# Merge-gate slots as seven products, output blocks normalised by ScalarE, transposes in another order, the sorted list loaded ahead of pair 1

## The chip, the cores and the metric

The kernel runs on one core of a Trainium2 chip. The engines of the core are called by their names in the profile: PE (TensorE), DVE (VectorE), ACT (ScalarE), POOL (GpSimd) and SP (SyncE, which here only issues transfers). The metric is the time of one execution in microseconds (us) on the device. It is read as the median of several runs. A separate profiled execution gives the trace; its span runs from the first to the last instruction.

## The reference, cut to what matters

Two trunk layers of a decoder serve 256 prompt tokens and 8 x 4 sample tokens (288 tokens in all), with D = 1024. The part around the change is the token mixing of each layer, and the entry to its experts:

```
z = h @ w_in                       # columns u, v, q, k, vr, gr, ga, gb
...
y, r_new = retention(q, k, vr, r0, chunk)      # 4 heads, value width 512
y = head_groupnorm(y).reshape(B, T, R_V_WIDTH) # (y - mean) * rsqrt(var + EPS), by head
b = silu(gr) * y
merged = sigmoid(ga) * (a @ w_a_out) + sigmoid(gb) * (b @ w_b_out)
return merged @ w_o, r_new, v_rows
...
# channel mixing: top-1 of 4 groups, top-2 of its 8 experts, 32 experts in all
```

## The kernel before

The program is written out by hand. `layer_steps(l)` lists the steps of a layer as pairs (kind, i); every engine walks through the same list and does its own share of each step, in order. What an engine does first is therefore set by the list, and an instruction that waits holds up all that stands behind it on its engine.

Weights come in slots of 2 MB through a ring of four buffers (`ring0` to `ring3`); SP issues load n as soon as the reader of load n - 4 is done. Results of PE go to banks of PSUM (`ps0` to `ps6`, in turn; `ps7` is kept for a few). Each tile of a step takes the next of the seven banks. `wait_free` makes PE wait until the previous tile of that bank has been read, and `taken` is the reader's word that it has (semaphores `acc_free0` to `acc_free7`).

**Two ways to multiply by a slot.** `feature_major` takes a slot as 4 column groups x 8 products of 128x288: 32 matmuls, and two instructions for each. `feature_seven` cuts weights and tokens in two halves each and makes seven products of half sizes instead of eight (m1, m3, c11, m5, m6, m7, m4), 56 matmuls of 128x144. For that someone has to form four sums of the tokens (`token_sums`: s1 to s4), DVE has to form four differences of the weights (`turn_first`, `turn_rest`: 128x1024 each), and the seven results are put together by DVE (`join`, six additions), with ACT doing one copy (`first_partial`) and the function of the gate (`bend`). In the kernel before, the merge gate gb is the only input slot that goes through `feature_major`: slot ("gb", 0) in one step, slot ("gb", 1) in two, ("gb", 1) and ("gc", 1).

**Retention.** For head i the list has: kt (4 transposes of keys), sc (scores), r1 (the output block of the first 128 tokens, tile y0), y (the block of the second 128, tile y1). Steps st 4 to st 7 update the sample states between them. A step st b makes 2 x 4 matmuls against the state in the ring (into `ps7`) and 2 x 4 outer products from `kzm` into eight banks; each group of four outer products waits until all its four banks are free. DVE reads these eight (L2072). POOL makes `kzm` for a later step (L751). Step ysum closes the block of the sample tokens.

An output block of 128x512 is treated thus, before: DVE takes its moments (L1562, L1564), POOL makes rstd = (var + eps)^-0.5 (two instructions, L717 and L719), DVE subtracts the mean and multiplies by the gate rows `sg` in one instruction, which frees the bank (L2064), and ACT multiplies the rows by rstd in SBUF (L1292). Then nine transposes of four matmuls turn them over (bts for the samples, bt 0 to bt 7), ACT and DVE copying them to `bT` in turn. Four b slots (`feature_seven`) and two o slots (`feature_major`) follow. The keys and final state of a head (step f, 2 x 2 matmuls of 128x512, and fout) can be done at any time after its kt.

**Experts.** After routing, POOL stores all token rows in an order sorted by expert to DRAM (`sorted_rows`, five indirect transfers, L771). SP waits until they have landed, loads them back (five loads, L685), and PE transposes them to feature order (step gather, inside pair 0). Experts come in pairs p = 0 to 15, three slots each: two for gate and up (steps ("pair", p, 0) and ("pair", p, 1)), one for down. Where SP stands in that wait, the loads behind it wait too. The place is fixed by these lines:

```
if LOADS[n][1] == ("pair", 1, 1):
    layer = LOADS[n][0]
    sp.wait_ge(sorted_stored, (layer + 1) * 16 * 5)
```

## Time and profile before

| | |
|---|---|
| runs before | 1589.27, 1591.90, 1594.05 us (median 1591.9) |
| the profiled execution: its own time | 1587.36 us |
| its span | 1585.8 us |
| PE busy | 1550.2 us (98% of the span) |
| DVE busy | 882.9 us (56%) |
| ACT busy | 270.4 us (17%) |
| POOL busy | 62.9 us (4%) |
| granted clock of PE | 0.999 of full speed |

The profiled execution took 1.56 us more than its span, and 4.5 us less than the median of the runs. A matmul in float32 shows as two instructions in the trace. Matmuls overlap, so that the time from the start of one group to the start of the next says more than the duration printed with it.

### The profile page before, as it was taken

To read this page: it belongs to the slowest core of one execution; us is meant where nothing else is said; L and a number is where in the kernel's file an instruction comes from. 1 tells how busy PE (TensorE), PEld (TensorE's weight loads), DVE (VectorE), ACT (ScalarE), POOL (GpSimd) and SP (SyncE) were. 2 spreads that over 40 slices of the span, in tenths; PEclk is the share of its full clock that TensorE was granted. 3 is DMA by queue.
4 is the path that set the end of the run, shared out by engine and by line. 5 is a ranking of instruction groups with operands and counts; after the bars stand their busy time and mean duration, and the time that the engine had idled before them with its cause. 6 is when DMAs were issued, how large, how long until landed. Compare 5 with 4: busy or idle time off the path is not lost.

```text
span 1585.8 us, 24952 instructions
## 1 busy us (share of the span) xinstructions
PE 1550.2 (98%) x10010; PEld 1067.3 (67%) x10010; DVE 882.9 (56%) x1832; ACT 270.4 (17%) x556; POOL 62.9 (4%) x107
## 2 busy tenths in 40 slices
PE   6999999999999989999999999999999999999997
PEld 3999887775797544444449999886649965444443
DVE  2776864665752634344458768556485535434436
ACT  3110000112200421111131100011121033111111
POOL 0000000001001100000000000000010011000000
PEclk9999999999999999999999999999999999999999
DMA  9834665688843899999984437537886457999993
GB/s 396 334 111 160 261 271 226 268 342 329 334 160 113 317 366 422 420 421 421 422 352 153 161 142 286 193 127 307 335 342 249 160 224 275 416 419 421 422 420 138
DMA packets 49811, 461.43 MB, mean 291 GB/s; under 512 B 5968, under 2 KB 6224, under 8 KB 10144
## 3 DMA queue, kind: packets, MB, share of 16 engines
q1 hardware_dynamic: 44656, 414.38, 65.9%
q10 hardware_dynamic: 3456, 37.75, 5.7%
q0 software_dynamic: 1584, 7.69, 1.2%
q8 instruction: 82, 1.34, 0.3%
q14 instruction: 33, 0.27, 0.0%
HBM read 415.88 MB, written 43.91 MB: 290 GB/s over the span
## 4 chain that ended last, share of the span: by engine, by line
PE 86%; issue 8%; DMA 2%; DVE 1%; ACT 1%; POOL 1%; SPq 0%; POOLq 0%; DVEq 0%; ACTq 0%
PE ps L810 86%; DMA ring<-stream 1%; DMA ovd<-sorted_rows 1%; DMA sorted_rows<-work,packed_rows 1%; ACT work L1292 0%; POOL kzm L751 0%; POOL rstd L719 0%; POOL sorted_rows L771 0%; DVE rope L1611 0%; DVE hT L2187 0%; POOLq L718 0%; SPq L685 0%; DVEq L1555 0%; ACT hT L1292 0%; ACT modp L1292 0%
## 5 line engine op out<-in xcount | busy, mean ns | idle before, releaser
L810 PE MATMUL ps<-work,ring 128*128 128x144 f32 (+1 forms) x2624 | 358.2, 298 | 0.0
L810 PEld LDWEIGHTS ps<-work,ring 128*128 128x128 f32 x2624 | 341.0, 190 | 13.6 <-DVE ring L1653 0.2
L810 PE MATMUL ps<-ring,work 128*64 128x512 f32 x1472 | 323.9, 595 | 1.4 <-ACT work L1292 1.4
L810 PEld LDWEIGHTS ps<-ring,work 128*64 128x64 f32 x1472 | 106.6, 137 | 202.5 <-issue 202.4
L1292 ACT ACTIVATE work<-ps 128x256 f32<-128x256 f32 (+5 forms) x228 | 97.2, 433 | 720.9 <-PE ps L810 679.9
L810 PE MATMUL ps<-ring,hT 128*32 128x128 f32 (+2 forms) x1776 | 169.9, 312 | 3.0 <-ACT hT L1292 3.0
L810 PE MATMUL ps<-hT,ring 128*128 128x144 f32 (+1 forms) x1024 | 165.6, 317 | 0.0
L810 PEld LDWEIGHTS ps<-hT,ring 128*128 128x128 f32 x1024 | 145.8, 190 | 16.6 <-issue 3.6
L810 PE MATMUL ps<-work 128*128 128x288 f32 (+3 forms) x608 | 152.1, 393 | 3.4 <-DVE hT L2161 2.6
L810 PEld LDWEIGHTS ps<-ring,hT 128*32 128x32 f32 (+1 forms) x1776 | 126.1, 132 | 39.4 <-issue 26.5
L810 PEld LDWEIGHTS ps<-work 128*128 128x128 f32 (+1 forms) x608 | 100.6, 185 | 54.0 <-issue 26.9
L810 PE MATMUL ps<-ring,ovd 128*128 128x256 f32 x576 | 130.2, 379 | 0.0
L2126 DVE TENSOR_TENSOR work<-work,ps 128x256 f32<-128x256 f32 x32 | 13.5, 421 | 194.6 <-ACT work L1292 194.6
L810 PEld LDWEIGHTS ps<-ring,ovd 128*128 128x128 f32 x576 | 109.4, 190 | 14.9
L1723 DVE TENSOR_TENSOR hT<-hT,ps 128x288 f32<-128x288 f32 x224 | 99.0, 452 | 10.8 <-PE ps L810 7.0
L2072 DVE SCALAR_TENSOR_TENSOR ring<-ring,ps 128x512 f32<-128x512 f32 x128 | 78.1, 681 | 45.3 <-PE ps L810 45.3
L1661 DVE TENSOR_TENSOR ring<-ring 128x1024 f32<-128x1024 f32 x46 | 56.4, 1225 | 57.7 <-PE ps L810 56.7
L1292 ACT ACTIVATE work<-work 128x512 f32 (+4 forms) x118 | 56.6, 522 | 149.4 <-DVE work L1683 119.0
L1653 DVE TENSOR_TENSOR ring<-ring 128x1024 f32<-128x1024 f32 x46 | 56.2, 1222 | 28.3 <-PE ps L810 27.1
L1663 DVE TENSOR_TENSOR ring<-ring 128x1024 f32<-128x1024 f32 x46 | 56.4, 1225 | 4.2
L1665 DVE TENSOR_TENSOR ring<-ring 128x1024 f32<-128x1024 f32 x46 | 56.0, 1218 | 0.0
L2167 DVE COPY work<-ps 128x512 f32<-128x512 f32 x32 | 22.1, 692 | 54.3 <-PE ps L810 54.3
(224 smaller groups left out, 1129.6 us busy)
## 6 DMA issues: line engine op xcount, KB each, us to landing
ring<-stream SPq DMA_DIRECT2D x194, 1024.0 KB, 10.4
ring<-stream SPq DMA_DIRECT2D x95, 2048.0 KB, 8.7
state_sample_out<-ring ACTq DMA_DIRECT2D x16, 2048.0 KB, 7.4
state_out<-prm ACTq DMA_DIRECT2D x8, 512.0 KB
work<-sorted_rows SPq DMA_DIRECT2D x6, 512.0 KB, 6.5
prm<-params SPq DMA_DIRECT2D x1, 2608.5 KB, 27.5
prm<-params POOLq DMA_DIRECT2D x1, 2608.5 KB, 16.7
cst<-consts SPq DMA_DIRECT2D x1, 1651.0 KB, 20.8
```

What stands on the lines that cost most here:

```text
L810: return nc.tensor.matmul(out, lhsT, rhs, start=start, stop=stop, **k)
L1292: return act.activation(out, in_, func, **k)
L1653: dve.tensor_tensor(b12, b12, b11, ALU.subtract).then_inc(weights_ready, 1)
L1661: dve.tensor_tensor(b22, b22, b12, ALU.subtract).then_inc(weights_ready, 1)
L1663: dve.tensor_tensor(b11, b22, b11, ALU.subtract).then_inc(weights_ready, 1)
L1665: dve.tensor_tensor(b21, b21, b22, ALU.subtract).then_inc(weights_ready, 1)
L1723: taken(dve.tensor_tensor(hT[:, ft, :], hT[:, ft, :], out[:, 0:TOK], ALU.add), key)
L2072: taken(dve.scalar_tensor_tensor(state[:, h, dt, :], state[:, h, dt, :], math.exp(decay(h) * NT), out[:, :], ALU.mult, ALU.add), key)
L2126: taken(dve.tensor_tensor(hid[:, :, :], hid[:, :, :], up, ALU.mult), (l, pair, "gu"))
L2167: taken(dve.tensor_copy(yslot[:, 512:1024], out[:, :]), (l, pair, "y1"))
```

## The change

1. Both gb slots go through `feature_seven`; step gc is gone. The four token sums for them are made by POOL at step ("gr", 3), once a layer, into `ovd`. The gate values have new places. DVE turns their weights and joins their products; the token sums of `bT` for the b slots move into step ("gb", 1).
2. An output block is no longer touched by DVE after its moments. POOL makes rstd and `centre` = -mean x rstd (four instructions), ACT reads the block from PSUM with scale rstd and bias `centre` into `normal` (two buffers) and frees the bank, POOL multiplies it into the gate rows (`gate_rows`). For the last two blocks, those of head 3, DVE does that multiplication, at a new step ("last", 3).
3. The order: r1 0 behind gb 0, f 0 and fout 0 later, ysum ahead of r1 3; transposes bt 0, 1, 2, 4, 5, 6, bts, then f 0, then bt 3 and bt 7, and only then gb 1. Each transpose waits for its own rows. DVE copies bt 1, 3, 4, 5, 7, ACT bt 0, 2, 6.
4. In layer 0 the list of sorted rows is waited for and loaded ahead of ("pair", 1, 0), one slot earlier than before. Layer 1 stays.
5. Two constant tables are smaller or gone.

The diff, cut to its core:

```
-LATE_FINAL = [(1, 2, 3), (1, 2, 3)]
+LATE_FINAL = [(0, 1, 2, 3), (0, 1, 2, 3)]
...
-        + [("r1", 0), ("store", 3), ("gb", 0), ("st", 4), ("y", 0), ("store", 4), ("f", 0), ("fout", 0), ("kt", 1), ("sc", 1), ("st", 5), ("r1", 1), ("store", 5), ("y", 1)]
-        + [("kt", 2), ("sc", 2), ("st", 6), ("r1", 2), ("store", 6), ("y", 2), ("kt", 3), ("sc", 3), ("st", 7), ("r1", 3), ("store", 7), ("y", 3)] + ([] if 3 in LATE_FINAL[l] else [("f", 3), ("fout", 3)])
-        + [("ysum", 0), ("gb", 1), ("bts", 0)] + [("bt", i) for i in range(8)]
-        + [("gc", 1)] + [("b", i) for i in range(4)]
+        + [("store", 3), ("gb", 0), ("r1", 0), ("st", 4), ("y", 0), ("store", 4), ("kt", 1), ("sc", 1), ("st", 5), ("r1", 1), ("store", 5), ("y", 1)]
+        + [("kt", 2), ("sc", 2), ("st", 6), ("r1", 2), ("store", 6), ("y", 2), ("kt", 3), ("sc", 3), ("st", 7), ("ysum", 0), ("r1", 3), ("store", 7), ("y", 3)]
+        + [("bt", 0), ("bt", 1), ("bt", 2), ("bt", 4), ("last", 3), ("bt", 5), ("bt", 6), ("bts", 0), ("f", 0), ("bt", 3), ("bt", 7), ("fout", 0), ("gb", 1)] + [("b", i) for i in range(4)]
...
+LIST_BEFORE = [(0, ("pair", 1, 0)), (1, ("pair", 1, 1))]
 RIDE = TOK // 2
-SEVEN_KINDS = ("u", "ga", "a", "q", "k", "vr", "gr")
+SEVEN_KINDS = ("u", "ga", "gb", "a", "q", "k", "vr", "gr")
...
+NORMED = [(kind, i) for i in range(HEADS - 1) for kind in ("r1", "y")] + [("ysum", 0), ("r1", HEADS - 1), ("y", HEADS - 1)]
+BY_VECTOR = LN_DONE + B_DONE - 2
+BT_BY_SCALAR = (0, 2, 6)
...
-                if LOADS[n][1] == ("pair", 1, 1):
+                if LOADS[n] in LIST_BEFORE:
...
             def inverse_root(l, n):
                 pool.wait_ge(var_ready, l * VARS + n + 1)
-                    pool.wait_ge(b_ready, l * B_DONE + n - 4)
+                    wait_reads(pool, [normed_of(l, n - 2)])
                 m = n % 2
+                pool.tensor_tensor(centre[:, m:m + 1], C("novr")[:, 0:1], moments[:, m, 0:1], ALU.subtract)
                 pool.tensor_tensor(rstd[:, m:m + 1], moments[:, m, 1:2], C("eps"), ALU.add)
                 pool.drain()
-                pool.tensor_tensor(rstd[:, m:m + 1], rstd[:, m:m + 1], C("half"), ALU.pow).then_inc(rstd_ready, 1)
+                pool.tensor_tensor(rstd[:, m:m + 1], rstd[:, m:m + 1], C("half"), ALU.pow)
+                pool.drain()
+                pool.tensor_tensor(centre[:, m:m + 1], centre[:, m:m + 1], rstd[:, m:m + 1], ALU.mult).then_inc(rstd_ready, 1)
+
+            def gate_rows(l, n):
+
+                if n == 3:
+                    pool.wait_ge(bent, BENT_AT[l, ("gr", 3)] + 1)
+                wait_reads(pool, [normed_of(l, n)])
+                rows = gate_of(n)
+                pool.tensor_tensor(rows, rows, normal[:, n % 2, :], ALU.mult).then_inc(b_ready, 1)
...
-                    elif kind == "r1":
+                    elif step == ("gr", 3):
+                        s1, s4, s2, s3 = sums_g
+                        half = KT // 2
+                        a11, a12, a21, a22 = hT[:, 0:half, RIGHT], hT[:, half:KT, RIGHT], hT[:, 0:half, LEFT], hT[:, half:KT, LEFT]
+                        wait_made(pool, (l, step, "m7"))
+                        pool.tensor_tensor(s1, a21, a22, ALU.add)
+                        pool.tensor_tensor(s3, a11, a21, ALU.subtract)
+                        pool.drain()
+                        pool.tensor_tensor(s2, s1, a11, ALU.subtract)
+                        pool.drain()
+                        pool.tensor_tensor(s4, a12, s2, ALU.subtract).then_inc(gate_sums_ready, 1)
+                    elif kind in ("r1", "y", "ysum"):
                         inverse_root(l, n_var)
-                        n_var += 1
-                    elif kind == "y":
-                        inverse_root(l, n_var)
-                        n_var += 1
-                    elif kind == "ysum":
-                        inverse_root(l, n_var)
+                        if kind == "ysum":
+                            wait_reads(pool, [(l, ("gr", n), "s") for n in range(4)])
+                        if n_var < BY_VECTOR:
+                            gate_rows(l, n_var)
                         n_var += 1
...
-                pe.wait_ge(sums_ready, 4 * l + sums_n)
+                if step[0] == "gb":
+                    pe.wait_ge(gate_sums_ready, l + 1)
+                else:
+                    pe.wait_ge(sums_ready, 4 * l + sums_n)
...
                     elif kind == "gb":
-                        feature_major(l, step, hT, range(4) if i == 0 else range(2))
-                    elif kind == "gc":
-                        feature_major(l, step, hT, range(2, 4))
+                        feature_seven(l, step, hT, sums_g, 0)
...
-                        pe.wait_ge(b_ready, l * B_DONE + B_DONE)
+                        pe.wait_ge(b_ready, l * B_DONE + BY_VECTOR - LN_DONE)
                     elif kind == "bt":
+                        tt, q = i // 4, i % 4
+                        pe.wait_ge(b_ready, l * B_DONE + (B_DONE if q == HEADS - 1 else 2 * q + tt + 1))
                         out = wait_free(pe, (l, step, "t"))
-                        tt, q = i // 4, i % 4
...
+            def normalise(l, n):
+
+                out = wait_made(act, normed_of(l, n))
+                if n >= LN_DONE + 2:
+                    act.wait_ge(b_ready, l * B_DONE + n - LN_DONE - 1)
+                act.wait_ge(rstd_ready, l * VARS + n + 1)
+                m = n % 2
+                taken(apply(normal[:, m, :], out[:, :], ACT.Identity, scale=rstd[:, m:m + 1], bias=centre[:, m:m + 1]), normed_of(l, n))
...
-                    elif kind == "ga":
+                    elif kind in ("ga", "gb"):
                         first_partial(l, step)
                         bend(l, step, parts_of(step), ACT.Sigmoid)
-                    elif kind in ("gb", "gc"):
-                        for name in tiles_of(step, l):
-                            out = wait_made(act, (l, step, name))
-                            taken(apply(sgb[:, 4 * i + int(name[1]), :], out[:, 0:TOK], ACT.Sigmoid), (l, step, name))
                     elif kind in ("a", "q", "k", "b"):
...
                     elif kind in ("r1", "y"):
                         if kind == "r1":
                             if i >= 1 and i - 1 not in LATE_FINAL[l]:
                                 store_final(l, i - 1)
-                        c = 0 if kind == "r1" else 1
-                        wait_reads(act, [(l, step, f"y{c}")])
-                        act.wait_ge(rstd_ready, l * VARS + n_var + 1)
-                        rows = sg[:, c, i * DV:i * DV + DV]
-                        apply(rows, rows, ACT.Copy, scale=rstd[:, n_var % 2:n_var % 2 + 1]).then_inc(b_ready, 1)
+                        if step != ("y", HEADS - 1):
+                            normalise(l, n_var)
+                            n_var += 1
+                    elif kind == "last":
+                        normalise(l, n_var)
                         n_var += 1
...
-                        settle()
-                        rows = sg[:, c, i * DV:i * DV + DV]
-                        if step == ("r1", 0):
-
-                            dve.wait_ge(bent, BENT_AT[l, ("gr", 3)] + 1)
-                        taken(dve.scalar_tensor_tensor(rows, out[:, :], moments[:, n_var % 2, 0:1], rows, ALU.subtract, ALU.mult), key)
...
-                    elif kind == "bt" and i % 2 == 1:
+                    elif kind == "last":
+                        dve.wait_ge(bent, BENT_AT[l, ("gr", 3)] + 1)
+                        for n in range(BY_VECTOR, n_var):
+                            wait_reads(dve, [normed_of(l, n)])
+                            rows = gate_of(n)
+                            dve.tensor_tensor(rows, rows, normal[:, n % 2, :], ALU.mult).then_inc(b_ready, 1)
+                    elif kind == "bt" and i not in BT_BY_SCALAR:
                         out = wait_made(dve, (l, step, "t"))
                         tt, q = i // 4, i % 4
                         taken(dve.tensor_copy(bT[:, 4 * q:4 * q + 4, tt * P:tt * P + P], cut(out[:, :], 4, P)), (l, step, "t"))
-                    elif kind == "gc":
-                        wait_reads(dve, [(l, ("bts", 0), "t")] + [(l, ("bt", n), "t") for n in range(8)])
-                        token_sums(bT, sums_b)
+                    elif kind == "gb":
+                        turn_first(l, step)
+                        if i == 1:
+                            wait_reads(dve, [(l, ("bts", 0), "t")] + [(l, ("bt", n), "t") for n in range(8)])
+                            token_sums(bT, sums_b)
+                        turn_rest(l, step)
+                        join(l, step, *parts_of(step)[1:])
...
-                            wait_reads(dve, tiles(l, ("gb", 0), ("c0", "c1", "c2", "c3")) + tiles(l, ("gb", 1), ("c0", "c1")) + tiles(l, ("gc", 1), ("c2", "c3")))
+                            dve.wait_ge(bent, BENT_AT[l, ("gb", 1)] + 1)
```

Three places in the order of instructions. First PE in layer 0, from the output blocks of head 3 (`scT`) on, before the change (the names are bank <- operands; ring1 holds the second gb slot; four matmuls `cst,work` are one transpose step, in the order bts, bt 0 to bt 7):

```order
L810 MATMUL ps1<-work,scT 128x512 [waits acc_free1,acc_free3,acc_free2,acc_free0,acc_free4,acc_free5,acc_free6]
L810 MATMUL ps2<-work,scT 128x512 [waits acc_free2]
L810 MATMUL ps2<-work,scT 128x512
L810 MATMUL ps3<-hT,ring1 128x288 [waits acc_free3,slot_loaded1]
L810 MATMUL ps3<-hT,ring1 128x288 x7
L810 MATMUL ps4<-hT,ring1 128x288 [waits acc_free4]
L810 MATMUL ps4<-hT,ring1 128x288 x7
L810 MATMUL ps5<-cst,work 128x128 [waits acc_free5,b_ready]
L810 MATMUL ps5<-cst,work 128x128 x3
L810 MATMUL ps6<-cst,work 128x128 [waits acc_free6]
```

The same place in the change, from the second of these blocks to the last state of head 0 (bt 5, bt 6, bts, then f 0; bt 0, 1, 2 and 4 stand in the part left out):

```order
L851 MATMUL ps1<-work,scT 128x512 [waits acc_free1,acc_free3,acc_free2,acc_free0,acc_free4,acc_free5,acc_free6]
L851 MATMUL ps2<-work,scT 128x512 [waits acc_free2]
L851 MATMUL ps2<-work,scT 128x512
L851 MATMUL ps3<-cst,work 128x128 [waits acc_free3,b_ready]
...
L851 MATMUL ps0<-cst,work 128x128 [waits acc_free0,b_ready]
L851 MATMUL ps0<-cst,work 128x128 x3
L851 MATMUL ps1<-cst,work 128x128 [waits acc_free1,b_ready]
L851 MATMUL ps1<-cst,work 128x128 x3
L851 MATMUL ps2<-cst,work 128x128 [waits acc_free2,b_ready]
L851 MATMUL ps2<-cst,work 128x128 x3
L851 MATMUL ps3<-work,prm 128x512 [waits acc_free3,acc_free1]
```

Half a gb slot that stood between the blocks and the transposes is gone from there. The sixth transpose step (bt 6) now takes bank 1, where the first block of head 3 lies, and the seventh (bts) takes bank 2, where the second lies.

POOL in layer 0, blocks y of head 1 and r1 of head 2, before:

```order
L717 TENSOR_TENSOR rstd<-moments,cst 128x1 [waits b_ready,var_ready]
L719 TENSOR_TENSOR rstd<-rstd,cst 128x1
L751 TENSOR_TENSOR kzm<-kzs,cst 128x256 [waits acc_ready4]
L717 TENSOR_TENSOR rstd<-moments,cst 128x1 [waits b_ready,var_ready]
L719 TENSOR_TENSOR rstd<-rstd,cst 128x1
```

and the last two blocks but one (block y of head 2, and ysum) in the change:

```order
L739 TENSOR_TENSOR rstd<-moments,cst 128x1
L741 TENSOR_TENSOR rstd<-rstd,cst 128x1
L743 TENSOR_TENSOR centre<-centre,rstd 128x1
L751 TENSOR_TENSOR work<-work,prm 128x512 [waits acc_free6,acc_free5,acc_free7,acc_free4,acc_free3]
L738 TENSOR_TENSOR centre<-cst,moments 128x1 [waits acc_free4,var_ready]
L739 TENSOR_TENSOR rstd<-moments,cst 128x1
L741 TENSOR_TENSOR rstd<-rstd,cst 128x1
L743 TENSOR_TENSOR centre<-centre,rstd 128x1
```

Every block but the last two now has a 128x512 multiplication on POOL, which waits until ACT has read the block out of its bank, and the next block's rstd stands behind it.

SP in layer 0 at the first experts, in the change (the rows of before differ in that the line ring3<-stream stands ahead of the three lines with sorted_rows0):

```order
L680 DMA ring0<-stream 128x2048 x2
L680 DMA ring1<-stream 128x2048 x2
L680 DMA ring2<-stream 128x2048 x2
L706 DMA work<-sorted_rows0 128x1024 x3
L706 DMA ovd<-sorted_rows0 128x1024
L706 DMA ovd<-sorted_rows0 64x1024
L680 DMA ring3<-stream 128x2048 x2
```

The load of ("pair", 1, 0) into ring3 now stands behind the wait for the stored list and behind its five loads.

## Rows read from the trace of the kernel before

**Rows 1.** The page: busy time by engine, and the chain that ended last.

```profile
PE 1550.2 (98%) x10010; PEld 1067.3 (67%) x10010; DVE 882.9 (56%) x1832; ACT 270.4 (17%) x556; POOL 62.9 (4%) x107
PE 86%; issue 8%; DMA 2%; DVE 1%; ACT 1%; POOL 1%; SPq 0%; POOLq 0%; DVEq 0%; ACTq 0%
```

**Rows 2.** Timeline of PE, layer 0: start, us, operation, count, idle before.

```profile
355.35 15.68 PE L810 MATMUL ps<-hT,ring 128*128 128x288 f32 x64
370.96 1.07 PE L810 MATMUL ps<-ring,prm 128*32 128x512 f32 x8
...
375.10 1.98 PE L810 MATMUL ps<-work,scT 128*128 128x512 f32 x4
376.92 3.60 PE L810 MATMUL ps<-work,kz 128*128 128x512 f32 x8
380.35 0.60 PE L810 MATMUL ps<-cst,work 128*128 128x128 f32 x4
...
394.90 1.14 PE L810 MATMUL ps<-work,kzm 32*128 32x512 f32 x8 [0.93 <-ACT prm L1292]
...
404.19 1.14 PE L810 MATMUL ps<-work,kzm 32*128 32x512 f32 x8 [0.57 <-ACT prm L1292]
...
407.94 7.92 PE L810 MATMUL ps<-hT,ring 128*128 128x288 f32 x32
415.70 4.09 PE L810 MATMUL ps<-cst,work 128*128 128x128 f32 x36
419.63 7.93 PE L810 MATMUL ps<-hT,ring 128*128 128x288 f32 x32
427.40 86.08 PE L810 MATMUL ps<-work,ring 128*128 128x144 f32 x576
```

**Rows 3.** Timeline of DVE, POOL and ACT between the last two states, layer 0.

```profile
398.67 0.70 DVE L1562 BATCH_NORM_STATS2 stats<-ps 128x6 f32<-128x512 f32 x1 [0.16 <-issue]
...
399.71 0.19 POOL L717 TENSOR_TENSOR rstd<-moments,cst 128x1 f32<-128x1 f32 x1 [5.87 <-DVE moments L1564]
400.04 0.55 POOL L719 TENSOR_TENSOR rstd<-rstd,cst 128x1 f32<-128x1 f32 x1
400.68 0.72 ACT L1292 ACTIVATE work<-work,rstd 128x512 f32<-128x512 f32 x1 [5.88 <-POOL rstd L719]
403.28 0.82 ACT L1292 ACTIVATE prm<-ps,cst 128x256 f32<-128x256 f32 x2
```

**Rows 4.** Groups by form, POOL and ACT: count, busy us, mean ns.

```profile
L766 POOL TENSOR_TENSOR work<-work 128x288 f32<-128x288 f32 x12 | 9.5, 792 | 186.7 <-ACT work L1292 186.7
L751 POOL TENSOR_TENSOR kzm<-kzs,cst 128x256 f32<-128x256 f32 x16 | 9.8, 615 | 444.3 <-ACT kzs L1292 334.3 <-PE ps L810 110.0
L1292 ACT ACTIVATE work<-ps 128x512 f32<-128x512 f32 x64 | 37.8, 598 | 96.9 <-PE ps L810 96.5
L1292 ACT ACTIVATE hT<-hT,mods,scaled 128x256 f32<-128x256 f32 x32 | 17.3, 592 | 8.6 <-DVE scaled L1605 4.7 <-DVE hT L1629 3.9
```

**Rows 5.** Timeline of DVE, first b slot's token sums and weights.

```profile
420.68 1.36 DVE L1638 TENSOR_TENSOR work<-work 128x1152 f32<-128x1152 f32 x1 [0.16 <-DVE work L2084]
426.09 1.22 DVE L1653 TENSOR_TENSOR ring<-ring 128x1024 f32<-128x1024 f32 x1
```

**Rows 6.** Timeline of PE, pair 0's list and pair 1's start: layer 0, then layer 1.

```profile
562.58 1.09 PE L810 MATMUL ps<-cst,work 128*128 128x128 f32 x8 [1.11 <-DMA work<-sorted_rows]
573.45 4.08 PE L810 MATMUL ps<-ring,work 128*64 128x512 f32 x18 [0.74 <-ACT work L1292]
...
1332.44 2.84 PE L810 MATMUL ps<-cst,work 128*128 128x128 f32 x24
1340.51 4.05 PE L810 MATMUL ps<-ring,work 128*64 128x512 f32 x17 [0.67 <-ACT work L1292]
```

**Rows 7.** Timeline of SP's queue: the list's first loads, layer 0, then layer 1.

```profile
555.07 1.91 SPq L685 DMA_DIRECT2D work<-sorted_rows  x3
...
1325.54 1.28 SPq L685 DMA_DIRECT2D work<-sorted_rows  x3
```

66 lines of the change are left out of this document (37 added, 29 removed).

## The prediction

> **What bounds the kernel now.** I read the page first. PE is busy for 98% of the span and carries 86% of the chain that ended last; DVE and POOL have 1% of it each [rows 1]. So a change is worth what it does to PE's program: instructions taken off it, and waits put into it. The second view is PE's timeline in the stretch between the first gb slot and the b slots. The reader is to see there that the groups follow each other without a gap but for two: 0.93 us ahead of the second half of st 6 and 0.57 us ahead of that of st 7, both ended by ACT [rows 2]. These two are the places where the chain from block to block (moments, rstd, gate, rstd multiplied in) already reaches PE: a state step needs all eight banks, also the two that hold a head's output blocks and the one that holds its keys. DVE, POOL and ACT between these two waits are in [rows 3]. I call the starts of the second halves T6 = 394.90 and T7 = 404.19: one head takes 9.29 us.
>
> **What is taken off PE.** A gb slot in four column groups takes 370.96 - 355.35 = 15.6 us; the second, in two halves, 7.92 + 7.93 = 15.85 [rows 2]. In seven products it should take a quarter of what is left when two o slots are taken out of the group of four b and two o slots: (86.08 - 2 x 15.68)/4 = 13.7 us [rows 2]. That is 1.9 for a slot, -3.84 for a layer. What feeds it: POOL makes four sums of 128x576. POOL takes 0.79 us for 128x288 [rows 4] and 0.19 for 128x1 [rows 3], so 2.1 ns for an element of a row and 1.40 us for 576; the four take 5.6 us, with drains some 6.2. They start when m7 of gr 3 is done, which is at 355.35 less r1 0 (0.99), st 3 (375.10 - 370.96 = 4.14) and one product (1.96), at about 348.3; done at 354.5, wanted by the second product of gb 0 at 355.35 - 0.99 + 1.96 = 356.3. They are hidden, with 1.8 us to spare; without that cover gb 0 would wait for the excess. The weights' differences and the additions are DVE's, which stands idle for 44% of the span [rows 1], and cost nothing there; one exception is below.
>
> **What the blocks cost now.** Before, a block's bank was free as soon as DVE had its mean; POOL and ACT were behind that. Now the bank is free when ACT has read it, and ACT waits for POOL. The pieces:
> - POOL's rstd and centre: 0.19 for each of three small instructions, 0.55 for the power [rows 3], and two drains of 0.14 (the gap 399.90 to 400.04), together 1.40 where 0.88 stood. Bounds 1.2 (the third small one overlaps) and 1.6.
> - ACT from the bank: 0.598 for a plain 128x512 copy [rows 4]. With two operands that are columns, the row of 128x256 with two of them is 0.592, while the keys' copies with one are 0.82/2 = 0.41 [rows 3, 4]: 0.18 more. I take 0.78; bounds 0.60 and 0.85.
> - POOL's 128x512 multiplication: 0.19 + 511 x 2.1 ns = 1.26. Bounds 1.04 (by the kzm row, 0.615 for 256) and 1.41 (0.792 x 512/288) [rows 4].
>
> A rule of the Trainium skill is weighed here. The row has POOL at 2.1 ns for an element of a product of two tensors. The page "GPSIMD Engine Reference", Engine selection, holds that elementwise work belongs on VectorE and that GpSimd is about twice as slow for two inputs; its instruction table gives 4497 ns for 2048 elements, by proportion (an estimate) 1.12 us for 512. By that page the sum would be 0.8 us smaller than by the row.
>
> **One head.** With T the start of a state's second half: the first block's moments start at T + 3.77 (398.67), POOL at T + 4.81 (399.71) [rows 3]. POOL to 6.21; ACT 6.30 to 7.08; POOL's multiplication 7.16 to 8.42. The second block's rstd stands behind that on POOL: 8.42 to 9.82; ACT 9.91 to 10.69; behind it on ACT the next keys' copies, 0.82 [rows 3], to 11.43 with its wait. So the next second half starts at T + 11.5 in place of 9.29: +2.2 for st 6 and +2.2 for st 7. For st 4 the same chain from the end of gb 0: 0.99 for the block, 0.16 and 1.04 to POOL, 1.40, 0.09, 0.78, 0.09 give 4.55, and the second half is due 0.99 + 4.14 - 1.14 = 3.99 behind gb 0 [rows 2, 3]: +0.6. For st 5 gb 0's cover still serves: 0. Sum +5.0 a layer.
>
> **The end of the row, from T7.** PE ends y 3 at T7 + 3.75 (407.94) and has then nine transposes (3.93) and f 0 (380.35 - 376.92 = 3.43): 11.1 without waits [rows 2]. Before, half a gb slot stood ahead of the transposes; now it is behind. bt 0, 1, 2, 4, 5 are done at 3.75 + 5 x 0.44 = 5.9. bt 6 takes the bank of r1 3. ysum goes first: POOL 4.81 to 6.21, ACT to 7.08, POOL's multiplication to 8.42, rstd of r1 3 to 9.82, ACT to 10.69. So bt 6 waits 4.9 us. bts takes the bank of y 3: ACT, behind r1 3, has the state's store (a small one, 0.34) and the copies of bt 0 and bt 2 (0.6 each [rows 4]) before it, to 12.25; it reads y 3 to 13.03. bts starts at 13.1, f 0, bt 3 and bt 7 end at 13.1 + 0.44 + 3.43 + 0.87 = 17.85. Against 11.1: +6.75. Then gb 1: its fifth product needs a difference of weights that DVE makes behind the token sums of bT. DVE: bt 7's copy ends at 18.9, first difference 1.22, sums 426.09 - 420.68 = 5.41, second difference 1.22 [rows 5]: 26.8. The product is due at 17.85 + 4 x 1.96 = 25.7: +1.2.
>
> A layer: -3.84 + 5.0 + 6.75 + 1.2 = +9.1; two layers +18.2.
>
> **The list.** In layer 0 PE waits 1.11 us for the first rows of the list and gets from there (561.47) to pair 1 at 573.45: 12.0 us. In layer 1 the same stretch is 1340.51 - 1332.44 = 8.1, without a wait [rows 6]. SP gives out the list at 555.07 and 1325.54 [rows 7], 6.4 and 6.9 us ahead of PE's turn; in layer 0 a 2 MB slot was issued just ahead of it, and shares the DMA engines with it. With the list first, layer 0 can do what layer 1 does: -3.9. Bounds: -4.2, and 0 if pair 1's weights, now behind the list, come late instead. SP's own wait holds up that one load; with three slots already in the ring the loss should be hidden.
>
> **Sum.** 18.2 - 3.9 = +14.3: the profiled execution, 1587.4, becomes 1601.7. The median of the runs is 4.5 above it, which I carry over: 1591.9 + 14.3 = 1606.2. With all bounds at their low end +7.2, at their high end +20.7: 1599 to 1613. A measurement can tell about 0.3% from no change, 4.8 us.
>
> **The rivals.**
> 1. *Faster: the banks are not late.* If DVE, which no longer multiplies blocks, takes the moments sooner, and POOL's small instructions overlap, then only -7.7 for the four slots and -3.9 for the list are left: 1580. Against it: DVE's start of the moments follows the state's read, which the change leaves, and 0.93 and 0.57 us of wait were there already with a shorter chain [rows 2, 3]. It decides if the added waits of a layer are below some 5.8 us instead of 13: for that, ACT's last block would have to be done near T7 + 5.9. Chance 0.13, since the tail is an estimate from many pieces.
> 2. *No change:* half of the waits covered, 1588 to 1597. Chance 0.05.
> 3. *The list gives nothing:* the weights of pair 1 are late by what the list is early: 1610. Chance 0.10.
> 4. *POOL is slower than its rows,* or its sums arrive late for gb 0, so that it holds up every block: 1612 to 1620. Chance 0.09.
> 5. *The forecast:* 1606, own range 1599 to 1613. Chance 0.63.
>
> Faster than 0.3%: 0.13; within: 0.05; slower: 0.82. The range: 1594 to 1615 leaves out rival 1 and the upper part of rival 4, 0.18 together.
>
> **What would show it.** Right: a gb slot of about 13.7 us; about 3 us of wait ahead of the second halves of st 6 and st 7, ended by ACT; waits of 4 to 5 us ahead of bt 6 and about 2 ahead of bts; b 0 starting some 9 us later in layer 0, and 18 less 4 in layer 1's; the stretch from 561 to 573 cut to 8 us. Wrong: r1 3 read by ACT well before T7 + 9; POOL's multiplication under 0.8 us or beside DVE's work far over 1.4; a wait at pair 1 for its weights.

## The result and the profile after

The changed kernel takes 1615.8 us (median of four runs, 1614.5 to 1618.4) against 1590.9 for the kernel before on the same chip: ratio 1.0157, 95% interval 1.0142 to 1.0172, so 25 us slower. The direction was forecast, the size was not: 1606 was said, with an own range of 1599 to 1613 and an outer one of 1594 to 1615; the measured time lies just above both.

The profiled execution has a span of 1614.4 us against 1585.8, 28.6 more. First the page of the changed kernel: busy time, the granted clock in 40 slices, the chain that ended last.

```profile
PE 1559.3 (97%) x10202; PEld 1082.6 (67%) x10202; DVE 903.1 (56%) x1860; ACT 272.2 (17%) x558; POOL 101.8 (6%) x177
PEclk9999999999999899999999999999989999999999
PE 80%; issue 9%; DMA 3%; POOL 2%; DVE 2%; ACT 1%; POOLq 1%; DVEq 0%; SPq 0%; ACTq 0%
```

PE's share of the chain fell from 86% to 80% [rows 1], and POOL, DVE and DMA gained. PE's busy time rose by 9 us although the change takes work off it: some of its groups ran longer. In two slices of PEclk the granted clock is below 90%; no slice before was.

PE in layer 0, changed kernel, from gb 0 to b 0 (start, us, operation, count, idle before):

```profile
354.74 2.23 PE L851 MATMUL ps<-hT,ring 128*128 128x144 f32 x16
...
368.56 1.02 PE L851 MATMUL ps<-work,scT 128*128 128x512 f32 x2
...
373.14 1.14 PE L851 MATMUL ps<-work,kzm 32*128 32x512 f32 x8 [0.50 <-ACT prm L1334]
...
388.49 1.14 PE L851 MATMUL ps<-work,kzm 32*128 32x512 f32 x8 [0.83 <-ACT prm L1334]
...
392.71 1.30 PE L851 MATMUL ps<-work,kzm 32*128 32x512 f32 x8 [2.09 <-ACT prm L1334]
393.94 4.33 PE L851 MATMUL ps<-work,scT 128*128 128x512 f32 x6
...
404.27 1.14 PE L851 MATMUL ps<-work,kzm 32*128 32x512 f32 x8 [1.18 <-ACT prm L1334]
405.34 2.84 PE L851 MATMUL ps<-work,scT 128*128 128x512 f32 x6
408.02 2.35 PE L851 MATMUL ps<-cst,work 128*128 128x128 f32 x20
415.09 1.09 PE L851 MATMUL ps<-cst,work 128*128 128x128 f32 x4 [4.73 <-ACT prm L1334]
416.82 1.08 PE L851 MATMUL ps<-cst,work 128*128 128x128 f32 x4 [0.65 <-ACT prm L1334]
417.70 5.18 PE L851 MATMUL ps<-work,prm 128*128 128x512 f32 x8
422.72 1.04 PE L851 MATMUL ps<-cst,work 128*128 128x128 f32 x8
423.59 2.13 PE L851 MATMUL ps<-hT,ring 128*128 128x144 f32 x16
...
432.74 4.19 PE L851 MATMUL ps<-ovd,ring 128*128 128x144 f32 x32 [1.14 <-DVE ring L1706]
...
438.72 86.08 PE L851 MATMUL ps<-work,ring 128*128 128x144 f32 x576
```

The reader is to see two things. The waits stand where they were forecast: ahead of st 4, st 6 (at both of its halves, 0.83 and 2.09), st 7, bt 6, bts and gb 1's fifth product. Two are shorter than said: that of st 7 (1.18 for about 3) and that of bts (0.65 for about 2), because PE's slower work ahead of them filled a part. And the same group has two durations: six instructions of `scT` take 4.33 us behind the wait of 2.09, and 2.84 one head later; the eight of f 0 take 5.18 us where eight such took 3.60 [rows 2]. The windows of the changed kernel, with the granted clock as the third number from the end:

```profile
408.00:414.00 6.00, 2.36 (x21) 2.10 (x19) 3.81 (x8) 0.78 (x1) 3.30 (x9) 1.00 0.86 309
414.00:421.00 7.00, 5.26 (x12) 2.97 (x13) 1.98 (x3) 3.78 (x9) 1.50 (x5) 0.51 1.02 412
421.00:424.00 3.00, 3.00 (x17) 1.99 (x16) 0.64 (x2) 1.19 (x2) 0.00 (x0) 1.00 0.42 180
```

PE was busy for 2.36 of the 6 us from 408 to 414; from 414 to 421 it was granted 0.51, the lower of its two levels (1.2 of 2.4 GHz), and then the full clock again. The clock fell at the end of the long wait, and bt 6, bts and f 0 behind it paid.

The chain itself, POOL and ACT of the changed kernel around head 3 (block ysum, then r1 3 and y 3):

```profile
409.07 0.19 POOL L738 TENSOR_TENSOR centre<-cst,moments 128x1 f32<-128x1 f32 x1 [4.28 <-DVE moments L1609]
409.21 0.19 POOL L739 TENSOR_TENSOR rstd<-moments,cst 128x1 f32<-128x1 f32 x1
409.54 0.55 POOL L741 TENSOR_TENSOR rstd<-rstd,cst 128x1 f32<-128x1 f32 x1
410.23 0.19 POOL L743 TENSOR_TENSOR centre<-centre,rstd 128x1 f32<-128x1 f32 x1
411.48 1.26 POOL L751 TENSOR_TENSOR work<-work,prm 128x512 f32<-128x512 f32 x1 [1.06 <-ACT prm L1334]
```

```profile
410.54 0.78 ACT L1334 ACTIVATE prm<-ps,centre,rstd 128x512 f32<-128x512 f32 x1 [6.37 <-POOL centre L743]
414.17 0.78 ACT L1334 ACTIVATE prm<-ps,centre,rstd 128x512 f32<-128x512 f32 x1 [2.85 <-POOL centre L743]
```

POOL's four small instructions take 409.07 to 410.42 = 1.35 us (1.40 said), ACT 0.78 (0.78), POOL's multiplication 1.26 (1.26). The second place is layer 0's routing, the same groups before (first fence) and in the changed kernel (second):

```profile
541.93 6.20 PE L810 MATMUL ps<-prm,work 128*128 128x128 f32 x48 [1.03 <-DVE prm L1818]
548.06 1.92 PE L810 MATMUL ps<-ring,cT 128*32 128x512 f32 x16
```

```profile
553.26 10.86 PE L851 MATMUL ps<-prm,work 128*128 128x128 f32 x48 [1.04 <-DVE prm L1863]
564.05 3.64 PE L851 MATMUL ps<-ring,cT 128*32 128x512 f32 x16
...
572.56 7.09 PE L851 MATMUL ps<-ring,prm 128*64 128x512 f32 x32 [0.40 <-issue]
...
588.90 10.52 PE L851 MATMUL ps<-ring,work 128*64 128x512 f32 x48 [0.67 <-ACT work L1334]
```

The diff doesn't touch these instructions, and the wait ahead of them is the same 1.03 us. Before, the clock stayed up; now it was 0.51 from 554 to 568, and the two groups cost 10.79 + 3.58 us instead of 6.13 + 1.86. The last line, a group of 48 instructions, is the end of the list's stretch: pair 0's down slot, then pair 1's gate and up slots (573.45 in the kernel before, which the prediction calls the start of pair 1).

The 28.6 us by place, from the starts of groups in both traces: layer 0 to b 0, 438.72 - 427.40 = 11.3; from there to the end of the list's stretch +4.1 (routing at the low clock +6.4, a gap of 0.5, the list -2.7); the stretch from there to b 0 of layer 1 +11.2 (1230.46 - 588.90 against 1203.86 - 573.45); layer 1's list +1.5; the rest +0.5.

### The profile page after: what moved, and what is told of

Read it like the earlier page. It is cut to its first block, busy times and chain, and to the rows that moved or that the text cites. A ratio compares the mean times of both kernels' runs of the same rounds, so it can differ in the third digit from the quotient of the medians.

```text
span 1614.4 us, 25507 instructions
## 1 busy us (share of the span) xinstructions
PE 1559.3 (97%) x10202; PEld 1082.6 (67%) x10202; DVE 903.1 (56%) x1860; ACT 272.2 (17%) x558; POOL 101.8 (6%) x177
## 4 chain that ended last, share of the span: by engine, by line
PE 80%; issue 9%; DMA 3%; POOL 2%; DVE 2%; ACT 1%; POOLq 1%; DVEq 0%; SPq 0%; ACTq 0%
PE ps L851 80%; DMA ring<-stream 2%; POOL work L751 1%; DMA ovd<-sorted_rows 1%; POOLq L742 1%; DMA state_out<-prm 1%; DVEq L1600 0%; ACT work L1334 0%; ACT prm L1334 0%; POOL kzm L783 0%; DMA sorted_rows<-work,packed_rows 0%; DVE rope L1656 0%; POOLq L740 0%; DVE hT L2233 0%; POOL centre L743 0%
## 5 line engine op out<-in xcount | busy, mean ns | idle before, releaser
L851 PE MATMUL ps<-hT,ring 128*128 128x144 f32 x960 | 128.2, 287 | 0.0
L851 PEld LDWEIGHTS ps<-hT,ring 128*128 128x128 f32 x960 | 121.6, 190 | 3.4 <-issue 3.2
L851 PEld LDWEIGHTS ps<-ring,ovd 128*128 128x128 f32 x576 | 109.4, 190 | 14.9
L1768 DVE TENSOR_TENSOR hT<-hT,ps 128x288 f32<-128x288 f32 x224 | 99.0, 452 | 10.8 <-PE ps L851 7.0
L1706 DVE TENSOR_TENSOR ring<-ring 128x1024 f32<-128x1024 f32 x50 | 61.2, 1225 | 55.2 <-PE ps L851 54.1
L1698 DVE TENSOR_TENSOR ring<-ring 128x1024 f32<-128x1024 f32 x50 | 61.0, 1220 | 27.5 <-PE ps L851 26.2
L1708 DVE TENSOR_TENSOR ring<-ring 128x1024 f32<-128x1024 f32 x50 | 61.3, 1225 | 4.6
L1710 DVE TENSOR_TENSOR ring<-ring 128x1024 f32<-128x1024 f32 x50 | 60.9, 1218 | 0.0
```

The source lines that it names most:

```text
L851: return nc.tensor.matmul(out, lhsT, rhs, start=start, stop=stop, **k)
L1698: dve.tensor_tensor(b12, b12, b11, ALU.subtract).then_inc(weights_ready, 1)
L1706: dve.tensor_tensor(b22, b22, b12, ALU.subtract).then_inc(weights_ready, 1)
L1708: dve.tensor_tensor(b11, b22, b11, ALU.subtract).then_inc(weights_ready, 1)
L1710: dve.tensor_tensor(b21, b21, b22, ALU.subtract).then_inc(weights_ready, 1)
L1768: taken(dve.tensor_tensor(hT[:, ft, :], hT[:, ft, :], out[:, 0:TOK], ALU.add), key)
```

## Experiments

Each kernel was run beside the kernel before, so ratios are to it. Most start from the changed kernel. Where a version is called so many us faster than the changed kernel, the two medians are subtracted, though they are of different chips; by the ratios the 8 us of e4 are 7 and the 11 us of e6 are 9. T6 and T7 are, as in the prediction, the starts of the second halves of st 6 and st 7.

**e1: the early list alone, put into the kernel before.**

```
-                if LOADS[n][1] == ("pair", 1, 1):
+                if LOADS[n] in [(0, ("pair", 1, 0)), (1, ("pair", 1, 1))]:
```

> The kernel before, with one edit: in layer 0 the sorted list is waited for and loaded ahead of pair 1's first slot. My theory (the trace of the changed kernel has the stretch from the state store to the first expert matmul 2.7 us shorter in layer 0): 2.5 to 4 us faster than before, about 1588, the mean granted clock unchanged at 0.999, PE's wait for the list gone in layer 0. Rival (the list gives nothing, since pair 1's weights come late instead): within 1 us of before, with a new wait of PE ahead of pair 1 or 2.

Measured: 1591.4, ratio 1.0007 (0.9998 to 1.0017). The list gives nothing to the whole. The time from pair 0 to pair 15 in layer 0 (from down slot to down slot) rose from 223.2 to 224.4 us, with 14.9 us a pair from the fifth on; the kernel before has 14.75 up to its last steps. The loss is not a wait ahead of pair 1 or 2, as I had the rival say, but a slower step from pair to pair. Nor did PE come early in this trace, with a fall of the clock in the routing and one in the list's stretch: pair 0's down slot starts at 574.27, before at 573.45. SP's queue, before (first fence) and in e1 (second):

```profile
550.05 1.42 SPq L659 DMA_DIRECT2D ring<-stream  x2
```

```profile
555.00 1.28 SPq L685 DMA_DIRECT2D work<-sorted_rows  x3
...
557.35 2.44 SPq L659 DMA_DIRECT2D ring<-stream  x3
```

The slot that went out at 550.05 now goes out behind the list, 7.3 us later, and from 550 to 560 the profile has 293 and 221 GB/s moved (by 5 us) where it had 407 and 395. Further on both kernels move 421 GB/s; at that rate three slots of 2 MB take 14.9 us (an estimate from these two figures), which is the step seen. Time in which the stream of weights stood is not made up again.

**e2: blocks treated as before, the rest as changed.**

```
-                pool.tensor_tensor(centre[:, m:m + 1], C("novr")[:, 0:1], moments[:, m, 0:1], ALU.subtract)
...
-                taken(apply(normal[:, m, :], out[:, :], ACT.Identity, scale=rstd[:, m:m + 1], bias=centre[:, m:m + 1]), normed_of(l, n))
+                apply(rows, rows, ACT.Copy, scale=rstd[:, n % 2:n % 2 + 1]).then_inc(b_ready, 1)
...
+                        taken(dve.scalar_tensor_tensor(rows, out[:, :], moments[:, n_var % 2, 0:1], rows, ALU.subtract, ALU.mult), normed_of(l, n_var))
```

> The changed kernel with the output blocks treated as before (DVE subtracts the mean, multiplies by the gate rows and frees the bank; ACT multiplies by rstd in SBUF), everything else as changed: the order, gb in seven products, the list. My theory (the longer chain POOL, ACT, POOL on each block makes PE wait, and the waits pull the clock down): the wait ahead of st 4 gone, those of st 6 and st 7 back to about 0.9 and 0.6 us, the one ahead of bt 6 gone, one of 2 to 3 us ahead of bts left (the bank of y 3), the mean granted clock back above 0.995, 1588 to 1597 us. Rival (the time is lost by the seven products or by the order, the blocks only look late): 1605 or more, with the clock still at 0.988.

Measured: 1600.9, ratio 1.0061 (1.0045 to 1.0078); clock 0.991 to 0.995. So 15 of the 25 us go with the new treatment of the blocks; the other 10 go with the order, since e9 below, with the same seven products, the same old blocks and another order of head 3's last steps, stands level with before. Both parts hold the falls of the clock that came with them. The tail of this kernel on PE:

```profile
399.73 1.14 PE L844 MATMUL ps<-work,kzm 32*128 32x512 f32 x8 [0.92 <-ACT prm L1327]
...
403.48 2.35 PE L844 MATMUL ps<-cst,work 128*128 128x128 f32 x20
407.43 0.63 PE L844 MATMUL ps<-cst,work 128*128 128x128 f32 x4 [1.60 <-DVE work L2096]
409.39 0.63 PE L844 MATMUL ps<-cst,work 128*128 128x128 f32 x4 [1.33 <-DVE work L2096]
410.80 5.30 PE L844 MATMUL ps<-work,prm 128*128 128x512 f32 x8 [0.78 <-ACT work L1327]
```

Even with the short chain the new order waits 1.6 and 1.3 us at the banks of head 3, and f 0 runs at the low clock behind it. The upper end of my expectation was 4 us too low: I had foreseen one of these waits and no fall of the clock. This trace, of the slowest of the four runs, has the fall in the routing as well (the group of 48 takes 10.79 us, as in the changed kernel).

**e3: the changed kernel with the list late** (`LIST_BEFORE = [(0, ("pair", 1, 1)), (1, ("pair", 1, 1))]`).

> The changed kernel with the list's place as before in layer 0. My theory (the early list gives 2.7 us in layer 0): 1617 to 1620. Rival (it gives nothing or costs, and the 1.5 us that layer 1 loses at its list come from it): 1613 to 1616.

Measured: 1614.8, ratio 1.0154 (1.0137 to 1.0171): level with the changed kernel. The rival's number came out. In its trace the routing kept its clock (6.13 us) and the stretch of the list took 20.98 us instead of 16.34, with a fall of the clock inside it. The two nearly cancel in that one execution. In layer 1 the list's stretch is back at 15.10. That the early list of layer 0 costs the 1.5 us there, as the rival has it, is not shown: with the list early e4 and e6 have 15.11 and 15.24, e2 and e9 17.19 and 17.27.

**e4: PE's wait ahead of bt 6 filled.** Work added, no result used:

```
+                        if i == 6:
+                            wait_reads(pe, [(l, "ysample")])
+                            for _ in range(8):
+                                mm(ps[YBANK][:, 0:SEQ], ones[:, :], xT[:, 0, 0:SEQ], True, True)
```

> The changed kernel with eight matmuls of 128x256 on PE ahead of transpose step bt 6 in each layer, where PE otherwise waits 4.7 us; their results are not used, and they can start once ysum's block is read. My theory (the clock falls to half because PE stands idle there, and that makes bt 6, bts and f 0 slower: f 0 took 5.0 us against 3.4): with the wait filled the clock stays up there, f 0 takes 3.4 us again, b 0 starts about 1.5 to 2 us earlier in each layer, and the whole is 3 to 5 us faster than the changed kernel although PE does more; if the group of 48 matmuls in layer 0's routing (10.9 us against 6.2, at half clock) also keeps its clock because it starts at another moment, 9 to 12 us faster, 1604 to 1607. Rival (the clock there has nothing to do with the idle time): 1615 to 1617, clock 0.988, f 0 still 5 us.

Measured: 1607.6, ratio 1.0113 (1.0096 to 1.0130), 8 us faster than the changed kernel; clock 0.994 to 0.996.

```profile
411.25 3.72 PE L851 MATMUL ps<-xT,ones 128*128 128x256 f32 x16 [1.00 <-ACT prm L1338]
414.98 0.63 PE L851 MATMUL ps<-cst,work 128*128 128x128 f32 x4
416.72 0.63 PE L851 MATMUL ps<-cst,work 128*128 128x128 f32 x4 [1.11 <-ACT prm L1338]
417.18 3.60 PE L851 MATMUL ps<-work,prm 128*128 128x512 f32 x8
```

With matmuls that do nothing in the gap, bt 6 starts as in the changed kernel (T7 + 10.83, against 10.82), f 0 is back at 3.60, gb 1 starts at T7 + 17.34 instead of 19.32, and b 0 comes 2.1 us earlier; in layer 1 the tail is 2.1 us shorter too. The idle time set the clock here, not the kind of work. These two give 4 us at their places. The other large difference between the two traces is the routing, which lacks the long fall here (b 0 to the end of the list's stretch takes 143.35 us instead of 150.18; a short fall just ahead of the group of 48, from 546.5 to 550.0, was hidden by the wait behind it). Pairs of 14.9 us and waits for weights then hand 4.0 us back in layer 0. So the 8 us of the whole are not the filling's alone.

**e5: four such matmuls right ahead of b 0 in layer 0,** where PE doesn't wait.

> The changed kernel with four matmuls of 128x256 more on PE in layer 0, right ahead of b 0, whose results are not used: some 1.9 us of work and no wait added. My theory (whether the clock falls at the group of 48 matmuls in layer 0's routing hangs on the moment at which PE comes to the 1.04 us wait ahead of it; in the trace of the changed kernel the fall costs 6.4 us there, in the one with the list late it did not happen): the group of 48 takes 6.2 us instead of 10.8 and the whole is 3 to 5 us faster than the changed kernel, though it does more. Rival (the fall belongs to the wait and its neighbours, not to the moment): 1.9 us slower than the changed kernel, the group still at 10.8 us.

Measured: 1614.6, ratio 1.0154 (1.0137 to 1.0170). The group of 48 took 6.20 us, the number of my theory, and the clock over the whole rose to 0.990 to 0.994. But this doesn't test the theory: the clock had fallen just ahead of the group (551 to 555), so that PE came to it late and without its wait:

```profile
551.41 3.62 PE L851 MATMUL ps<-ring,cT 128*32 128x512 f32 x16
```

These 16 instructions take 1.92 us in the kernel before. Layer 1's routing had a fall too, and the whole gained only 1 us. Neither theory nor rival is shown.

**e6: the multiplication into the gate rows by DVE for all blocks** (POOL's `gate_rows` gone, DVE multiplies block n - 1 behind the moments of block n).

> The changed kernel with the multiplication of normalised rows into the gate rows on DVE for all blocks (after the moments of the next block), POOL only making rstd and centre. My theory (on POOL the multiplication, 1.26 us, stands ahead of the next block's rstd, and so lies on the chain): second half of st 7 follows that of st 6 after some 9.5 us instead of 11.6, the wait ahead of bt 6 falls from 4.7 to about 2.5 us, each layer some 5 us faster, the clock falls less often; 1598 to 1606. Rival (the longer ACT step and the order do it, POOL's multiplication is hidden): 1612 to 1617.

Measured: 1604.6, ratio 1.0101 (1.0083 to 1.0119), 11 us faster than the changed kernel. T6 to T7 is 9.95 us instead of 11.56; the wait ahead of bt 6 is 3.14 instead of 4.73 (2.5 was said). POOL's multiplication lay on the chain: both places are 1.6 us shorter. The trace also sets a bound to what this gives. bts now waits 2.26 us for ACT instead of 0.65, f 0 still runs at the low clock, and b 0 comes 2.5 us earlier in layer 0, not 5. A larger part of the difference between the two traces, 7.35 us between b 0 and the end of the list's stretch, is that this one has no fall in the routing.

**e7: f 0 right behind y 3.**

```
-        + [("bt", 0), ("bt", 1), ("bt", 2), ("bt", 4), ("last", 3), ("bt", 5), ("bt", 6), ("bts", 0), ("f", 0), ("bt", 3), ("bt", 7), ("fout", 0), ("gb", 1)]
+        + [("f", 0), ("bt", 0), ("bt", 1), ("bt", 2), ("last", 3), ("bt", 4), ("bt", 5), ("fout", 0), ("bt", 6), ("bts", 0), ("bt", 3), ("bt", 7), ("gb", 1)]
```

> The changed kernel with step f 0 right behind y 3, ahead of the transposes, and the transposes in the order bt 0, 1, 2, 4, 5, 6, bts, 3, 7 behind it. My theory (PE waits for the chain of head 3's blocks, and 3.4 us of work put ahead of that wait cover it): gb 1 starts about 4 us earlier in each layer (15.2 us behind the start of st 7's second half instead of 19.3), 1604 to 1611. Rival (the end of the chain is ACT's, and ACT's copies of f 0 delay it as much as they cover): 1614 to 1618.

Measured: 1608.4, ratio 1.0117 (1.0097 to 1.0137). gb 1 starts 14.9 us behind T7 (15.2 was said). The expected time held. T7 itself came 2.5 us later in this trace, so that b 0 of layer 0 gains 1.9 us in it.

**e8: old blocks, and gb 1 between y 3 and the transposes.**

```
+        + [("gb", 1), ("bts", 0)] + [("bt", i) for i in range(8)] + [("f", 0), ("fout", 0)] + [("b", i) for i in range(4)]
```

> The changed kernel with the old treatment of the output blocks (as in e2) and with gb 1 between y 3 and the transposes, then bts, bt 0 to 7 and f 0, the token sums of bT at b 0. My theory (the seven products save 3.5 us a layer, and with gb 1 as cover nothing waits for head 3's blocks; the token sums, 5.4 us, are covered by f 0 and b 0's first product but for 1 to 2 us): 1583 to 1589, clock above 0.995, faster than before. Rival (the seven products cost elsewhere what they save): 1590 to 1597.

Measured: 1598.8, ratio 1.0059 (1.0042 to 1.0076). Neither number (1583 to 1589, rival 1590 to 1597): a new wait of 2.95 us ahead of gb 1's third product, for ACT's copy of the first product. ACT gets to it only after y 3's rstd. The seven products have their own needs of ACT and DVE, which the column groups had not.

**e9: e8 with that mended:** ACT's last multiplication by rstd behind gb 1, DVE's first difference of weights ahead of y 3's moments.

> The kernel of e8 (old treatment of the blocks, gb 1 between y 3 and the transposes) with two steps of head 3 moved: ACT multiplies y 3's rows by rstd behind gb 1 and not ahead of it, DVE makes gb 1's first difference of weights ahead of y 3's moments. My theory (in e8 the third product of gb 1 waited 2.95 us for ACT's copy of the first, which stood behind y 3's rstd, and the clock fell behind it): that wait falls below 0.5 us, b 0 starts 24.9 to 26 us behind T7 instead of 29.65, 1583 to 1590. Rival (another wait takes its place): 1594 to 1600.

Measured: 1591.3, ratio 1.0004 (0.9995 to 1.0014), clock 0.995 to 0.998. The wait is 0.98 us now (below 0.5 was said), b 0 stands 26.2 us behind T7. Level with before and not faster, and again between the two numbers; b 0's second product now waits 1.04 us for the token sums of bT, which the old order hid behind half a gb slot.

**e10: e9 with two matmuls put into the routing's wait.**

> The kernel of e9 with the two matmuls of e12 as well. My theory: the group of 48 in layer 0's routing keeps its clock, 1581 to 1587, and no slower than e9 in any case; faster than before by 2 to 9 us. Rival: same as e9.

Measured: 1591.6, ratio 1.0009 (0.9999 to 1.0018): the rival. Its trace has the group of 48 at 6.03 us, and the pairs of layer 0 at 14.9 us from the ninth on. The fall of the clock is not gone, it stands ahead of the group now:

```profile
529.00:538.00 9.00, 9.00 (x71) 6.53 (x70) 4.60 (x24) 4.96 (x9) 0.00 (x0) 1.00 0.53 200
539.00:542.00 3.00, 3.00 (x19) 0.74 (x18) 2.26 (x14) 0.00 (x0) 1.08 (x1) 0.50 0.01 3
```

By the profile PE had been busy for all of the 9 us ahead of it, with small groups, and its last wait, at 528.7, was 0.23 us. So not every fall stands behind a wait.

**e11: e1 with the same two matmuls.**

> The kernel before with the early list (e1) and the two matmuls of e12. My theory (e1's gain of 2 to 3 us at the list was eaten by falls of the clock at other places): 1586 to 1590, the clock above 0.997. Rival (the list gives nothing): 1590 to 1592.

Measured: 1590.5, ratio 0.9998 (0.9988 to 1.0007): the rival again. In its trace pair 0's down slot starts 3.7 us earlier than before (569.72 against 573.45) and pair 15's half a microsecond later (797.16 against 796.66). What PE waited for between the two (line, releaser, us in total, times, longest):

```profile
PE ps L810 <- ACT work L1296: 1.5, 2, 0.8
PE ps L810 <- DMA ring<-stream: 1.3, 1, 1.3
PE ps L810 <- DVE hT L2165: 1.3, 1, 1.3
```

The second row isn't there in the kernel before; of the first, 0.8 us ahead of pair 1 is new too. The rest is the step of 14.9 us. All that the list gave is handed back, most of it at the weights' transfers, and as in e1 the slot behind the list went out late (556.41).

**e12: the two matmuls in the routing of the changed kernel.**

> The changed kernel with two matmuls of 128x256 (0.9 us) put on PE into the 1.04 us for which it waits ahead of the group of 48 in layer 0's routing; their results are not used, and nothing else moves. My theory (the fall of the clock at that group needs PE's idle time just ahead of it): the group of 48 takes 6.1 us instead of 10.8 and the weights group behind it 1.9 instead of 3.6, 1608 to 1611. Rival (the fall is that of a moment, whatever PE does): 1615 to 1617, the group still at 10.8 us.

Measured: 1612.5, ratio 1.0138 (1.0116 to 1.0159), but its four runs lie between 1609.5 (clock 0.992) and 1619.7 (0.987). The profiled one is the slowest: the clock had fallen ahead of the group already, which took 8.09 us, and the two matmuls, now at the low clock, were late themselves. Inconclusive for the trace; the median moved as my theory had it, less than I said.

**e13: gb 0 alone in seven products, in the kernel before** (its order, blocks and list; gb 1 as column groups; the gates at the new places).

> The kernel before (its order, its treatment of the blocks, the list late, gb 1 in two halves of column groups) with one part of the change: gb 0 in seven products, its token sums by POOL, its weights and additions by DVE, the gates at their new places. My theory (a slot in seven products takes 13.8 us against 15.6 and costs PE nothing elsewhere, and the experts' weights, which come at 14.9 us a pair where PE could take one in 14.7, follow the earlier start of the b slots): 1.8 us less in each layer, 1586 to 1588.5, the stretch from b 0 to pair 15 of layer 0 unchanged at 369 us. Rival (what is saved ahead of the experts is waited for again at the weights, as with the early list, or the sums of POOL come late): 1590 to 1592.

Measured: 1591.0, ratio 0.9999 (0.9988 to 1.0011). PE and ACT at gb 0:

```profile
359.62 2.12 PE L849 MATMUL ps<-ovd,ring 128*128 128x144 f32 x16
362.88 2.23 PE L849 MATMUL ps<-hT,ring 128*128 128x144 f32 x16 [1.13 <-ACT rope L1338]
```

```profile
361.80 0.72 ACT L1338 ACTIVATE work<-work,rstd 128x512 f32<-128x512 f32 x1 [8.25 <-DVE work L2112]
362.43 0.39 ACT L1338 ACTIVATE rope<-ps 128x288 f32<-128x288 f32 x1
```

The copy of the first product stands behind r1 0's multiplication. It is the same wait as in e8; with it the slot takes 15.21 us, 0.4 less than in column groups. The rival's number came out, for neither of its reasons: the pairs of layer 0 step at 14.75, and POOL's sums are not waited for.

**e14: e13 with gb 0 ahead of r1 0** (`[("store", 3), ("gb", 0), ("r1", 0), ("st", 4)`).

> The kernel of e13 with gb 0 ahead of r1 0, as in the changed kernel. My theory (in e13 the third product of gb 0 waited 1.13 us for ACT's copy of the first, which stood behind r1 0's rstd, and that ate most of the 1.8 us of the slot): the wait is gone, b 0 starts some 1.3 us earlier in each layer than in e13, 1587 to 1589, faster than before by 2 to 4 us. Rival (the gain is lost again at the experts' weights or to the clock): 1590 to 1592.

Measured: 1589.1 against 1590.0, ratio 0.9990 (0.9978 to 1.0003), over 12 runs. The fastest is 1585.4, the fastest of before beside it 1587.1. The wait is gone and the slot takes 13.82 us. Between the two sides: a gain of up to 3.5 us is possible, none is shown.

## Why the forecast was right in sign and short in size

**Right, term by term (layer 0).** A slot in seven products: 368.56 - 354.74 = 13.82 (13.7 said). POOL's gate sums ran from 349.03 to 355.03, wanted at 356.80. The added wait of st 4: 0.57 (0.6). T6 to T7: 11.56 (11.5). bt 6 starts at T7 + 10.82 (10.8), bts at T7 + 12.55 (13.1), gb 1's product waits 1.30 (1.2). The pieces of the chain were right to 0.05 us. e6 and e2 show that the chain carries it: without POOL's multiplication T6 to T7 and the wait of bt 6 are 1.6 us shorter each, with the old treatment b 0 of layer 0 comes 6.8 us earlier. Rivals 1 and 2 fell. The measured time lies in the range of rival 4, but its mechanism is not what happened: POOL ran at its rows, and its sums were done before gb 0 wanted them.

**The step that failed.** The tail ends at T7 + 19.3 and not 17.85. "f 0, bt 3 and bt 7 end at 13.1 + 0.44 + 3.43 + 0.87" takes each duration from a trace in which PE hardly ever stood idle [rows 2]; I added waits of 4.9 us to PE and kept its durations. Measured it was 12.55 + 0.88 + 5.02 + 0.87: bts came 0.55 earlier than said, and it and f 0 took 2.0 us more at the low clock. e4 shows the cause: with the wait filled the same sum ends at T7 + 17.34. Layer 1 has it again, T7 + 19.48. The changed trace shows the clock at half in both layers behind the wait of st 6 (from 393.5 to 397.0, and from 1185 to 1188.7) and behind that of bt 6 (from 414.0 to 420.7, and from 1206 to 1212.8). Not all low clock costs time: at st 6, where the instructions of `scT` took 1.5 us more, the wait of st 7 was shorter by as much (T7 is set by the chain).

This step accounts for 3.1 us of the 14.3 by which the forecast for the trace was short (28.6 against 14.3). The rest, below, is the routing with 6.9 (the fall and the gap of 0.5), the two lists with 2.7, the slots with 0.7, and 0.9 in small pieces. In the medians the forecast was short by 10.6 only, because the trace before was 3.5 us faster than the median of its kernel.

How much all falls cost can be estimated from the kernel before: in its 79 runs beside the experiments the mean clock lies between 0.992 and 0.999, and the time falls with it, from 1594.6 (two runs) to 1587.6 (two runs), 0.8 us for each 0.001 by a straight line. Its mean is 0.996, the changed kernel's runs have 0.987 to 0.989: 8 x 0.8 = 6.4 us of the 10.6 by which the forecast was short, as an estimate; by the two ends (1.0 for 0.001) 8.

**The routing, a term that the sum didn't have.** In the profiled execution it cost 6.4 us. Its cause stays open, and it isn't the change's alone: of the 16 traces 12 have a fall of the clock in layer 0's routing. In seven it lies in the group of 48, which then takes 10.8 us (the changed kernel, e2), 9.3 (e8, e9, e13), 8.0 (e12) or 7.7 (e7); in e1, e4, e5, e10 and e14 it lies just ahead, is mostly hidden by the wait, and the group takes 6.0 to 6.1. Only the kernel before, e3, e6 and e11 have none there. e9 and e13, whose times are level with before, lose 3.2 us by it in their traces. That the moment at which PE comes there decides fits all of them, but no run sets the moment by itself, so it is argued and not shown. The trace before gives one draw out of several, and with 0.999 it was the best of its kind: its span of 1585.8 was not a typical one. I had carried over the 4.5 us to the median without asking what they were.

**Mis-sized terms.** The slots: both were counted as 15.6 - 13.7. By the starts the second takes 7.76 + 7.77 = 15.53 in two halves (15.85 summed the printed durations), and a slot in seven products takes 13.82: -3.5 a layer, not -3.84. **The list:** -2.7 in layer 0 in place of -3.9; and layer 1, whose order was not touched, lost 1.5 at its own list (two waits for the last rows, 0.87 and 0.34 us), which no term had. e1, e3 and e11 show more: the early list gives nothing to the whole. That was rival 3 (0.10), though not as "late for pair 1". The sentence that failed is "with three slots already in the ring the loss should be hidden": in e1 and e11 the weights behind the list come late for good, and the pairs step at 14.9 us instead of 14.75. In the changed kernel itself PE comes to the pairs 15 us later, and there the loss was hidden: 222.98 us from pair 0 to pair 15, against 223.21.

**The high end.** The prediction's own bounds add up to more than its +20.7: two layers of some 2.4 us (0.2 for POOL's rstd, 0.07 for ACT and 0.15 for the multiplication, wherever they are counted) and 3.9 for the list give about +23, 1615 and not 1613. The measured time is above that too.

**Other parts.** The gain of the slots, counted as -7.7, was nearly always eaten: in part by ACT's place in the order (e8, e13), in part by the token sums of bT (e9). No version beat the kernel before by more than the measurement can tell; e14 is nearest, and nothing else of the change has shown a gain.

## What to carry to other kernels

When an estimate puts waits of 2 us and more into an engine that was busy throughout, its own durations behind those waits are no longer those of the old trace: add a term for the clock, or fill the gap. One trace does not give the size of that term: here the same routing ran with and without a fall in kernels of the same median. Ask of each gain what the next stream behind it can take: time saved ahead of a stretch that runs at the rate of its transfers comes back there, as waits or as a slower step, and a load moved behind a wait can hold up that whole stream. And a cheaper form of a product brings helpers on other engines; each of them must find its engine free at that moment, so look at what stands ahead of it in that engine's order.
